# Two-block diffusion transformer forward on one core: small expert passes on raw fp32 weights in two column halves, and a small pass between the two wide ones

## The edit

Small passes no longer split the weights. Each unit is multiplied raw, as fp32, with the 64 tokens as 64 stationary columns; two matmuls that follow each other write the two column halves of the array (output partitions 0 to 63 and 64 to 127, rows(k)), each summing half of the contraction, and the halves are added where the high and low results were added before. So the copies of ScalarE, the subtractions of VectorE, the low parts of tokens and hidden rows, and the second set of matmuls are gone from small passes; where a wide pass follows a small one, its first three units are still split at the end of the small pass. The second wide pass moves from place 2 to place 3, with a small pass between; a table says which expert each pass takes. The diff, cut to its core:

```diff
--- before.py
+++ after.py
-BIG_PASSES = (1, 2)
+BIG_PASSES = (1, 3)
+BIG_PLACES = (1, 2)
+PLACE_OF_PASS = (1, 3, 2, 4, 5, 6, 7)
 LARGEST = BIG_PASSES[0]
 LAST_TURN = 2
 AGAIN = 5
 PASSES = EXPERTS + AGAIN
-UNSPLIT = [2] + list(range(7, 2 * PAIRS, 4)) + [33, 38]
-SPLIT = [q for q in range(MOE_UNITS) if q not in UNSPLIT]
...
+        xs = nc.alloc_sbuf_tensor_at("tokens", [P, KD, SMALL], F32, offset=tile_at(8))
+        gs = nc.alloc_sbuf_tensor_at("hidden", [P, FT, SMALL], F32, offset=tile_at(14))
...
+                def hidden_ready(p):
+
+                    return here("hidden low" if wide else "hidden kept", p)
+
+                def small_unit(q, factors):
+
+
+                    pe.wait_ge(moe_loaded[q % MOE_RING], i * (16 * MOE_UNITS // MOE_RING) + 16 * (q // MOE_RING + 1))
+                    for o, left, cols, first, last in factors:
+                        ins = mm(o, left, moe_slot(q)[0][:, cols], first, last)
+                    ins.then_inc(*tick(moe_used, kind, "spent", q))
...
-                    if not wide and q in UNSPLIT:
-                        pe.wait_ge(moe_loaded[q % MOE_RING], i * (16 * MOE_UNITS // MOE_RING) + 16 * (q // MOE_RING + 1))
-                        for o, left, cols, first, last in factors:
-                            ins = mm(o, left[0].bitcast(F32), moe_slot(q)[0][:, cols], first, last)
-                        return ins.then_inc(*tick(moe_used, kind, "spent", q))
-                    high = moe_high(high_turn(q, wide))
-                    pe.wait_ge(*(here("high", q) if split_here(q, wide) else before("next high", high_turn(q, wide))))
-                    if not wide:
-                        for o, left, cols, first, _ in factors:
-                            mm(o, left[0], high[:, cols], first, False)
-                        pe.wait_ge(*low_done)
-                        for o, left, cols, _, last in factors:
-                            ins = mm(o, left[0], low[:, cols], False, last)
-                        return ins.then_inc(*tick(moe_used, kind, "spent", q))
+                    high = moe_high(q)
+                    pe.wait_ge(*(here("high", q) if q >= AHEAD else before("next high", q)))
...
-                        ins = nc.tensor.transpose(bank[5 - 3 * (p % 2)][:, c * P:(c + 1) * P],
-                                                  ghid[:, p % 2, c * P:(c + 1) * P], C("ident"))
+                        o, h = bank[5 - 3 * (p % 2)][:, c * P:c * P + to.stop], ghid[to, p % 2, c * P:(c + 1) * P]
+                        ins = nc.tensor.transpose(o, h, C("ident")) if wide else mm(o, h, C("ident", SMALL)[to, :])
...
+                        else:
+                            small_unit(q, [(bank[3 + p % 2][rows(k), :], xs[:, 4 * b + k, :], slice(k * TOK, (k + 1) * TOK),
+                                            b == 0 and k < 2, b == 1 and k >= 2) for k in range(4)])
...
+                    if not wide:
+                        small_unit(2 * PAIRS + q, [(bank[6 + n][rows(c), :], gs[:, 2 * q + c, :],
+                                                    slice(c * D + n * 512, c * D + n * 512 + 512), q == 0, q == PAIRS - 1)
+                                                   for n in range(2) for c in range(2)])
...
-                    if tag == ("n2", 1) and k == KD - 3:
-                        act.wait_ge(*done("used", len(HALVES) - 3))
-                        first_high(0)
...
-                if l:
-                    act.wait_ge(*done("used", len(HALVES) - 1))
-                    first_high(1)
...
-                    if not split_here(q, wide):
+                    if not wide or not AHEAD <= q < MOE_UNITS:
                         book.leave_out(e_scalars)
                         return
                     act.wait_ge(moe_loaded[q % MOE_RING], i * (16 * MOE_UNITS // MOE_RING) + 16 * (q // MOE_RING + 1))
-                    act.wait_ge(*here("spent", high_before(q, wide)))
-                    f(moe_high(high_turn(q, wide)), moe_slot(q)[0], ACT.Copy).then_inc(*tick(e_scalars, kind, "high", q))
+                    act.wait_ge(*here("spent", q - AHEAD))
+                    f(moe_high(q), moe_slot(q)[0], ACT.Copy).then_inc(*tick(e_scalars, kind, "high", q))
 
                 def next_high(q):
 
-                    u = split_units(wide_next)[q]
-                    act.wait_ge(moe_loaded[u], (i + 1) * (16 * MOE_UNITS // MOE_RING) + 16)
-                    act.wait_ge(*here("spent", split_units(wide)[q - AHEAD]))
-                    f(moe_high(q), moe_slot(u)[0], ACT.Copy).then_inc(*tick(e_scalars, kind, "next high", q))
+                    if not wide_next:
+                        book.leave_out(e_scalars)
+                        return
+                    act.wait_ge(moe_loaded[q], (i + 1) * (16 * MOE_UNITS // MOE_RING) + 16)
+                    if wide:
+                        act.wait_ge(*here("spent", MOE_UNITS + q - AHEAD))
+                    f(moe_high(q), moe_slot(q)[0], ACT.Copy).then_inc(*tick(e_scalars, kind, "next high", q))
 
...
-                act.wait_ge(*here("next high", AHEAD - 1))
-                f(es[:, 3:4], V("eps"), ACT.Copy)
+                act.wait_ge(*(here("next high", AHEAD - 1) if wide_next else here("y high", 1)))
+                f(es[:, 3:4], V("eps"), ACT.Copy).then_inc(*tick(e_scalars, kind, "pass left"))
...
-            vx.memset(ptg[:, :].bitcast(F32), 0.0)
-            for q in range(1, AHEAD - 1):
-                dve.wait_ge(*done("first high", q))
-                rest(q)
-            for b in range(2):
-                dve.wait_ge(*done("first kept", b))
-                step(vx.tensor_tensor(xh[:, 4 * b:4 * b + 4, SMALL:SLOTS],
-                                      bank[b][:, 0:4 * SMALL].rearrange("p (k t) -> p k t", k=4),
-                                      xh[:, 4 * b:4 * b + 4, 0:SMALL].bitcast(F32), ALU.subtract), "first low", b)
+            step(vx.memset(ptg[:, :].bitcast(F32), 0.0), "slot rows cleared")
             own()
-            dve.wait_ge(*done("first high", AHEAD - 1))
...
-                    if not split_here(q, wide):
+                    if not wide or not AHEAD <= q < MOE_UNITS:
                         book.leave_out(e_vectors)
                         return
                     dve.wait_ge(*here("high", q))
-                    rest(q, high_turn(q, wide)).then_inc(*tick(e_vectors, kind, "low", q))
...
                 def hidden_low(p):
+                    if not wide:
+                        book.leave_out(e_vectors)
+                        return
                     dve.wait_ge(*here("hidden kept", p))
-                    to = slice(0, SLOTS if wide else SMALL)
-                    rest_of = gl[:, 2 * p:2 * p + 2, :] if wide else gh[:, 2 * p:2 * p + 2, SMALL:SLOTS]
-                    vx.tensor_tensor(rest_of, bank[5 - 3 * (p % 2)][:, 0:LAT].rearrange("p (k t) -> p k t", k=2)[:, :, to],
-                                     gh[:, 2 * p:2 * p + 2, to].bitcast(F32), ALU.subtract)\
+                    vx.tensor_tensor(gl[:, 2 * p:2 * p + 2, :], bank[5 - 3 * (p % 2)][:, 0:LAT].rearrange("p (k t) -> p k t", k=2),
+                                     gh[:, 2 * p:2 * p + 2, :].bitcast(F32), ALU.subtract)\
...
                 for b in range(2):
+                    if not wide_next:
+                        book.leave_out(e_vectors)
+                        continue
                     dve.wait_ge(*here("gathered kept", b))
                     dve.wait_ge(*here("hidden", PAIRS - 1))
-                    rest_of = xl[:, 4 * b:4 * b + 4, :] if wide_next else xh[:, 4 * b:4 * b + 4, SMALL:SLOTS]
-                    vx.tensor_tensor(rest_of, bank[b][:, 0:4 * slots_next].rearrange("p (k t) -> p k t", k=4),
-                                     xh[:, 4 * b:4 * b + 4, 0:slots_next].bitcast(F32), ALU.subtract)\
+                    vx.tensor_tensor(xl[:, 4 * b:4 * b + 4, :], bank[b][:].rearrange("p (k t) -> p k t", k=4),
+                                     xh[:, 4 * b:4 * b + 4, :].bitcast(F32), ALU.subtract)\
                         .then_inc(*tick(e_vectors, kind, "gathered low", b))
...
                 for q in range(AHEAD - 1):
+                    if not wide_next:
+                        book.leave_out(e_vectors)
+                        continue
                     dve.wait_ge(*here("next high", q))
-                    rest(split_units(wide_next)[q], q).then_inc(*tick(e_vectors, kind, "next low", q))
+                    rest(q).then_inc(*tick(e_vectors, kind, "next low", q))
...
+    put("place", np.tile(np.array(PLACE_OF_PASS, np.float64), (P, 1)))
```

More of the change, by code:

```diff
@@ L116 @@
 ALL_UNITS = EARLY_AT + EARLY_MODS - EARLY_RING
-assert MOE_UNITS % MOE_RING == 0 and MOE_UNITS % AHEAD == 0 and len(SPLIT) % AHEAD == 0
+assert MOE_UNITS % MOE_RING == 0 and MOE_UNITS % AHEAD == 0 and AHEAD <= MOE_RING
 NT = 44
@@ L425, in moe_slot @@
             return (ring[:, r, :], ring_low[:, r, :]) if s < RING else (more[:, s - RING, :], more_low[:, s - RING, :])
```

(89 more changed lines are left out.)

12 lines of the change are left out of this document (4 added, 8 removed), and 2 rows, old and new, of the table _n.

## The program it belongs to

```python
def moe_swiglu(h, w_router, w1, w3, w2):
    logits = (h @ w_router).astype(jnp.float32)
    top_logit, top_idx = lax.top_k(logits, TOP_K)
    gates = jax.nn.softmax(top_logit, axis=-1)
    ...                                   # tokens sorted by expert, xblk: rows of one expert e
    y = (jax.nn.silu(xblk @ w1[e]) * (xblk @ w3[e])) @ w2[e]
    ...
    return jnp.zeros_like(h).at[tok].add(yb * gate[:, None])

x_lat = x_lat + g2 * ffn_out
out = rms_norm(x_lat, final_norm)
```

## Where the time went without the edit

| | before |
|---|---|
| time, median of 3 runs | 2660.08 us (2659.92 to 2661.28) |
| span of the profiled execution | 2660.3 us |
| PE busy | 2579.5 us (97%) |
| DVE (VectorE) busy | 1747.8 us (66%) |
| ACT (ScalarE) busy | 1376.6 us (52%) |
| ACT copies to weights_high, from ring, 128x2048 and 128x1024 | 442.8 us, x332 |
| HBM read | 529.50 MB |

### Its profile

How to read it: one execution, slowest core, us unless ns; L and a number is a source line. 1 busy time by engine, 2 the same in 40 slices (tenths; PEclk the granted TensorE clock), 3 DMA queues, 4 the chain that set the end, 5 groups by cost and what they waited for, 6 DMA issues and landing times. The chain is left out here.

```text
span 2660.3 us, 46550 instructions
## 1 busy us (share of the span) xinstructions
PE 2579.5 (97%) x18338; PEld 2049.6 (77%) x18338; DVE 1747.8 (66%) x2600; ACT 1376.6 (52%) x2029; POOL 0.2 (0%) x4
## 2 busy tenths in 40 slices
PE   8999999999999999999999999999999999999997
PEld 6787777888788888877877899678888866666665
DVE  4876575445422233357765667977659899898897
ACT  5534375223422222255344635765557777777775
POOL 0000000000000000000000000000000000000000
PEclk9999999999999999999999999999999999999998
DMA  7011274224222223210103455885569999999996
GB/s 292 2 51 33 79 262 152 95 95 167 80 95 95 95 95 131 102 68 2 51 33 127 161 184 195 347 365 206 206 247 344 363 404 423 417 422 417 416 422 277
DMA packets 74103, 533.20 MB, mean 200 GB/s; under 512 B 8128, under 2 KB 9536, under 8 KB 9536
## 3 DMA queue, kind: packets, MB, share of 16 engines
q1 hardware_dynamic: 73632, 528.84, 51.3%
q10 hardware_dynamic: 288, 1.74, 0.2%
HBM read 529.50 MB, written 1.05 MB: 199 GB/s over the span
## 5 line engine op out<-in xcount | busy, mean ns | idle before, releaser
L1711 ACT ACTIVATE arena<-bank 128x512 f32<-128x512 f32 (+6 forms) x564 | 267.0, 489 | 724.6 <-PE bank L610 651.5
L1711 ACT ACTIVATE weights_high<-ring 128x1024 fp32r<-128x1024 f32 (+1 forms) x332 | 442.8, 1342 | 269.7 <-PE bank L610 255.7
L2533 DVE TENSOR_TENSOR weights_low<-ring,weights_high 128x1024 fp32r<-128x1024 f32 x220 | 266.8, 1224 | 400.6 <-ACT weights_high L1711 400.5
L610 PE MATMUL bank<-h_low,weights_high 128*128 128x512 f32 (+1 forms) x960 | 347.3, 362 | 0.0
L2930 DVE TENSOR_TENSOR weights_low<-ring,weights_high 128x2048 fp32r<-128x2048 f32 x112 | 255.7, 2286 | 53.5 <-ACT weights_high L1711 53.2
L610 PE MATMUL bank<-arena 64*64 64x64 f32 (+5 forms) x4944 | 266.9, 242 | 15.6 <-DVE arena L2748 4.5
L610 PEld LDWEIGHTS bank<-arena 64*64 64x64 f32 (+3 forms) x4944 | 224.5, 143 | 39.1 <-issue 13.9
L610 PEld LDWEIGHTS bank<-h_low,weights_high 128*128 128x128 f32 x960 | 182.0, 190 | 27.3
L2930 DVE TENSOR_TENSOR more_weights_low<-arena,weights_high 128x2048 fp32r<-128x2048 f32 x78 | 178.3, 2286 | 30.3 <-ACT weights_high L1711 29.5
L610 PE MATMUL bank<-h_high_gates,weights_high 128*128 128x512 f32 (+1 forms) x512 | 173.1, 338 | 4.3 <-DVE weights_low L2533 3.6
L610 PE MATMUL bank<-h_high_ffn,weights_high 128*128 128x512 f32 x448 | 175.7, 392 | 1.4 <-DVE h_low L2540 0.8
(11 more groups left out here) (384 smaller groups left out, 5123.0 us busy)
## 6 DMA issues: line engine op xcount, KB each, us to landing
ring<-wstream SPq DMA_DIRECT2D x345, 1024.0 KB, 5.2
arena<-wstream SPq DMA_DIRECT2D x153, 1024.0 KB, 8.3
xT<-xin SPq DMA_DIRECT2D x2, 1024.0 KB, 6.2
cn<-consts SPq DMA_DIRECT2D x1, 1576.0 KB, 21.2
sm<-small SPq DMA_DIRECT2D x1, 1568.0 KB, 23.6
sm<-small ACTq DMA_DIRECT2D x1, 1568.0 KB, 10.8
out<-hT SPq DMA_DIRECT2D x2, 512.0 KB, 3.0
cn<-consts ACTq DMA_DIRECT2D x1, 130.0 KB, 3.0
```

Source lines behind the costliest of these rows:

```text
L610: return nc.tensor.matmul(o, lhsT, rhs, start=first, stop=last)
L1711: return nc.scalar.activation(o, i, func, **kw)
L2533: step(vx.tensor_tensor(ring_low[:, u % RING, cols], ring[:, u % RING, cols], wh[:, j % 4, :].bitcast(F32), ALU.subtract), "weights low", j)
```

## Measured

New time over old: 0.9888, so faster.

The changed kernel takes 2630.36 us (median of 4, 2629.09 to 2635.58) beside 2660.0 us for the kernel before on the same chip: a ratio of 0.9888 (95% interval 0.9876 to 0.99), so about 30 us or 1.1% faster. The prediction was 2613 us, 47 us faster, with a range of 2599 to 2628 us. The direction holds; the forecast gain was more than half too large, and the time lies above the range.

A forecast was written before the change was run, and what follows sets the result against it. The prediction took late small passes as bound by weight traffic, 2.51 us a unit, and wide passes as PE-bound. Its terms, -21 +10 -16 -12 -4 -4 = -47 us, gave 2613 us, range 2599 to 2628 us.

The forecast's parts named there:

- Late passes do not gain: Passes 4 to 7: bound by weight traffic at 2.51 us a unit, so dropping copies, subtractions and second matmuls frees only engines.
- a full ring of seven buffers taken as 17.6 us of traffic: After wide passes: seven loaded units, 17.6 us of traffic, give -16 us in the pass between, -12 us over passes 4 to 7.
- Pass 0: the same term: Pass 0: 35 refills at 2.51 us from the first at 1667 us end at 1755 instead of 1777 us, -21 us.
- The exposed start of a wide pass: Passes 1 and 3: each finds an empty ring, exposing its first copy and subtraction, +5 us each.
- The end: Between last copy and scatter, 10.7 us: without copy, subtraction and the spare units' work, some 4 us go.
- The strongest way to slower: Small passes: halves do not overlap and PE gets half the clock, 3.4 us a unit, 2850 us; slower had chance 0.04.

## Review

### Why the prediction was right in direction and wrong in size

**The main cause of the gain.** The small expert passes were put on raw fp32 weights, and one of them was moved between the two wide passes; the kernel went from 2660.0 to 2630.4 us. Most of what it gained is time in which the weight stream had stood idle. A small pass that streams without a stop takes 104.4 us for 42 units (422 GB/s), and it took 105.3 us before: nearly nothing was to be had there. 24.6 of the 32.6 us by which the span fell come from the three small passes that begin on a ring of buffers filled ahead: the first took 97.4 us instead of 109.7, the one between the wide passes 98.2 instead of the 105.3 of a late one, and the one behind the second wide pass 97.35 instead of 102.5. The rest lies before the first pass (4.9 us), in the three late passes and at the end. With half of the small passes' matmuls left out, a late pass still took 104.37 us and these three 96.9, 98.0 and 96.1 us, so it is traffic that paces them and not the matmuls. With six buffers instead of seven they took 101.4, 101.6 and 99.8 us and the kernel 8.0 us more, so it is the buffers loaded ahead that pay.

**Raw weights or the order.** The forecast took the two together. With raw weights and the old order the ratio to the kernel before was 0.9913, with the new order and split weights 0.999, with both 0.9888. Raw weights carry about 23 us; the order adds some 7 us (two intervals that just touch, borne out by the length of the passes) once the passes are light enough to use it, and 0 to 5 us without. In the kernel with split weights TensorE was busy for 103.82 of 103.87 us of the small pass between the wide ones, so a full ring could not be cashed in.

**Late passes do not gain: right.** The forecast said that copies, subtractions and second matmuls free engines and not the bound in the late passes. VectorE fell from 96.3 to 20.8 us in such a pass, and the pass by 0.9 us.

**The step that failed: a full ring of seven buffers taken as 17.6 us of traffic.** The forecast let a wide pass leave seven loaded units and took their whole traffic off what follows: 16 us in the small pass between the wide ones (11 with the exposed copy at its end), 12 us net in the last four. Measured were 7.1 and 4.4 us. By terms, the 14.4 us by which the spans fell short of the forecast are 5.1 in pass 0 with the border behind it, 3.8 in the pass between, 7.6 in the last four, less 2.1 us more than forecast at the start and the end. Against an unbroken pass of 104.4 us a full ring is worth 6.2 us between the wide passes and 7.05 us behind the second. The issue and landing times of the weight transfers show where the rest is. When the small pass behind the second wide one begins, at 2191.71 us, five of the seven units are loaded. The sixth was issued at 2189.24 us and lands at 2195.12, and the buffer of the last wide unit has only just been freed and is issued again at 2191.96:

```profile
2191.71 7.09 PE L596 MATMUL bank<-ring,tokens 128*64 128x512 f32 x32
2189.24 0.33 SPq L564 DMA_DIRECT2D arena<-wstream  x1
2191.96 0.33 SPq L564 DMA_DIRECT2D arena<-wstream  x1
```

A late pass begins with one loaded unit too, the one whose landing starts it, so it needs 42 landings to the start of the next pass. Five loaded units spare four landings, not seven. The table counts, for each of the three passes, what the landings spared are worth and what was lost again, against a late pass (landings 2.49 us apart, the first 2.43 us after its start):

| small pass of the changed kernel | loaded at its start | landings spared | worth | lost to a late first landing and wider spacing | lost to the exposed first copy of a wide pass | gain |
|---|---|---|---|---|---|---|
| pass 0 | 7 | 6 | 14.9 | 5.8 | 2.1 | 7.0 |
| between the wide passes | 5 | 4 | 9.9 | 1.6 | 2.1 | 6.2 |
| behind the second wide pass | 5 | 4 | 9.9 | 2.9 | 0 | 7.0 |

Why the landings of these passes stand 2.52 to 2.58 us apart, and not 2.49, was not taken apart by a run and stays open.

The transfers of a wide pass show why two of the seven are missing. A refill took 4.8 us from issue to landing there (the DMA issues of the changed kernel from 1800 to 1950 us: engine, count, KB, median us to landing), and near their ends one is issued every 4.5 us in the first wide pass and every 2.7 us in the second, so one or two are always on their way:

```profile
ring<-wstream SPq DMA_DIRECT2D x19, 1024.0 KB, 4.8
arena<-wstream SPq DMA_DIRECT2D x12, 1024.0 KB, 4.8
```

The Trainium skill, in "DMA: Bandwidth & Descriptors", section "Anatomy of one DMA", splits a transfer of the GpSimd path into about 2.0 us fixed and the bytes at 436 GB/s; by that estimate 1.049 MB take 4.4 us alone. This trace, on the SyncE queue, has 4.8 us.

**Pass 0: the same term, over-read by 5 us.** The forecast had it end at 1755 instead of 1777 us (22 us by these two times, 21 in its sum) and set 5 us against that for the first copy of the wide pass, 16 us net. Pass 0 lost 12.3 us and the first wide pass grew by 1.4, so 10.9 us net. The forecast counted 35 refills of 2.51 us from the issue of the first and left out the time that the first takes to land. In the changed kernel it is issued at 1661.84 us, when the first unit has been multiplied, and lands 4.8 us later, 6.9 us after the pass began, where a late pass gets its first landing after 2.43 us. So even a ring with all seven units loaded was worth 7.0 us.

**The exposed start of a wide pass: right in kind, one wait overlooked.** The forecast set 5 us for each start of a wide pass that finds no unit ready. TensorE does idle there until the first unit has been copied. At the start of the second wide pass of the changed kernel (timeline):

```profile
2063.90 1.91 ACT L1706 ACTIVATE weights_high<-ring 128x2048 fp32r<-128x2048 f32 x1 [22.96 <-DMA ring<-wstream]
...
2065.95 0.69 PE L596 MATMUL bank<-weights_high,tokens_high 128*128 128x512 f32 x1 [2.55 <-ACT weights_high L1706]
```

In the first wide pass it then waits again, 3.25 us, for output rows that stand behind two subtractions on VectorE:

```profile
1761.64 1.40 DVE L3334 SCALAR_TENSOR_TENSOR y_rows_low<-bank,rs,y_rows_high 128x512 fp32r<-128x512 f32 x2
...
1762.44 2.08 PE L596 MATMUL bank<-weights_high,more_tokens 128*128 128x512 f32 x4 [3.25 <-DVE y_rows_low L3334]
```

The same wait was 1.81 us before, and the four matmuls behind it took 1.18 us at full clock, where they now take 2.08 us at a granted clock of 0.5. With the output rows written ahead of these subtractions the wait was gone and the pass 3.6 us shorter, but 2.7 us came back at the borders, and the kernel took 2629.1 us. It is a small part of the miss: the first wide pass is 1.4 us longer than before, and the spans are 14.4 us short of the forecast gain.

**The end: right, and a little more.** The forecast took 4 us off the 10.7 us between the last weight copy and the scatter. The last unit now lands at 2599.7 us and the scatter starts at 2606.6, so 3.8 us went. Another 1.3 us went behind it: ScalarE's table load stood between the scatter and the norm, and now runs before the scatter. The first scatter matmul now starts 2.5 us after the output rows are written, with no wait that the profile shows; why stays open. The table load before and after:

```profile
2640.51 1.28 ACT L1711 ACT_TABLE_LOAD   x1 [1.21 <-DVE arena L3205]
2604.73 1.28 ACT L1706 ACT_TABLE_LOAD   x1 [1.29 <-issue]
```

**The strongest way to slower rested on a misread row.** The forecast counted the eight records of 3.60 us as eight matmuls, so it held that four matmuls of a unit cost 1.7 us even one behind the other, and that it took half the clock as well to make the kernel slower. They were four matmuls, 3.4 us one behind the other, above the 2.49 us of traffic. With all four in one column half a unit took 3.65 us and the kernel 2995.8 us (a single run), at full clock. The kernel is faster only because the two halves overlap, and that part of the forecast, which it called likely and not needed, was what everything hung on. The Trainium skill says in "FP8 and Floating Point Precision", section "TensorE Precision Notes", that true fp32 takes four passes through the array; 512 columns at the 2.4 GHz that the rows grant would be 0.213 us a pass and, as an estimate by that page, 0.85 us in all; the trace agrees (3.60 us for four matmuls). The clock was no danger: it stayed at 1.00 in late small passes, with gaps of half a microsecond in each unit.

### What to carry to other kernels

Where one stage is bound by a stream and its neighbour by compute, a lighter stage gains the time in which the stream stood idle at their border. That is less than the ring: here 6 to 7 us of a nominal 17.4. Count the units that have landed when the stage begins, take off the one that any stage begins with, and then take off what the stream loses until its first landing and what the next stage's first copy exposes. Before pricing a matmul from a row, count how many records one instruction of the source leaves: the records of one unit, divided by the matmuls that the code issues for it.

### What the runs showed of the hardware

- Two fp32 matmuls of 64 stationary columns and 512 moving ones, written to partitions 0 to 63 and 64 to 127, overlap almost fully: the four matmuls of a unit, eight records, took 1.94 us, against 3.65 us in one half.
- With half of the matmuls left out the granted clock of a late small pass fell from 1.00 to 0.74 on average, between its levels of 2.4 and 1.2 GHz, and the pass kept its 104.4 us. TensorE's busy time shows 82 us there instead of 94, so busy time fell much less than work.
- A 1 MB weight transfer took 4.8 us from issue to landing where it ran mostly by itself, and in a queue kept full one landed every 2.49 us.
- At the border into a wide pass the clock fell too. After 2.55 us of idle time, from 2063.4 us, the first matmuls followed each other every 0.43 us until about 2069.4 us, where four took 1.10 us; the granted clock of that stretch is 0.51, the level of 1.2 GHz.

```profile
2065.95:2069.40 3.45, 3.45 (x8) 2.74 (x9) 3.00 (x2) 2.69 (x3) 0.00 (x0) 0.51 1.03 430
...
2066.44 0.63 PE L596 MATMUL bank<-weights_high,tokens_low 128*128 128x512 f32 x1
...
2066.86 0.63 PE L596 MATMUL bank<-weights_high,tokens_high 128*128 128x512 f32 x1
...
2069.43 1.10 PE L596 MATMUL bank<-weights_low,tokens_high 128*128 128x512 f32 x4
```
